# Experts: up weights against one tile of tokens' high and low parts, down weights unsplit in fp32, another order of the expert loop

### Which function is being tuned?

```python
def expert_block(args):
    tk, c = args
    hid = jax.nn.silu(jnp.einsum('td,edf->tef', tk, w1)) * jnp.einsum('td,edf->tef', tk, w3)
    hid = hid * c[:, :, None].astype(hid.dtype)
    return jnp.einsum('tef,efd->td', hid, w2)      # w1, w3: 1024 x 256 each; w2: 256 x 1024
```

### Which lines change?

The tokens' high and low parts lie side by side in one 128-column stationary tile, so that two passes (weights' high, weights' low) do what three did, and the low part's product with the weights' low part comes with it; the sums of the two 64-row halves are joined by a copy on ScalarE (low_half) and an addition on VectorE (join). The down product takes unsplit weights and unsplit hidden values in plain fp32, the hidden values padded with zeros to 128 columns. Down units are no longer split and their raw slot is freed by TensorE. Two raw slots are added (four lent instead of two), two more units are loaded and two more are split before the experts begin, and the order of the steps within a turn is changed on TensorE, VectorE and ScalarE.

```diff
--- before.py
+++ after.py
@@ -148,7 +148,7 @@
     x2_dram = nc.dram_tensor("x2_scratch", [SEQ, D], F32, kind="Internal").ap()
 
     NR, NS = 3, 2
-    LENT_RAW, LENT_SPLIT = 2, 3
+    LENT_RAW, LENT_SPLIT = 4, 2
     raw = sb("raw", [P, NR, UNIT])
     whi = sb("whi", [P, NS, UNIT], F32R)
     wlo = sb("wlo", [P, NS, UNIT], F32R)
@@ -347,25 +347,33 @@
     UNITS = len(units)
 
 
+    whole = {unit["down", n][0] for n in range(NE)}
+    to_split = [j for j in range(UNITS) if j not in whole]
     raw_slot, split_slot, raw_prior, split_prior = {}, {}, {}, {}
     raw_in, split_in = {}, {}
+    for q, j in enumerate(to_split):
+        q -= to_split.index(MOE) if j < TWO else to_split.index(TWO) - 1
+        split_slot[j] = q % NS if j < MOE or j >= TWO else q % (NS + LENT_SPLIT)
+        split_prior[j] = split_in.get(split_slot[j])
+        split_in[split_slot[j]] = j
     for j in range(UNITS):
         raw_slot[j] = j % NR if j < MOE + 2 else (j - MOE - 2) % (NR + LENT_RAW) if j < TWO else \
             (j - TWO) % NR if j < LATE else 0 if j < unit["g2a", 0][0] else (j - unit["g2a", 0][0]) % NR
-        split_slot[j] = j % NS if j < MOE else (j - MOE) % (NS + LENT_SPLIT) if j < TWO else (j - TWO + 1) % NS
-        raw_prior[j], split_prior[j] = raw_in.get(raw_slot[j]), split_in.get(split_slot[j])
-        raw_in[raw_slot[j]] = split_in[split_slot[j]] = j
+        raw_prior[j] = raw_in.get(raw_slot[j])
+        raw_in[raw_slot[j]] = j
 
     def raw_place(j):
         s = raw_slot[j]
-        return raw[:, s, :] if s < NR else T[:, BANK + UNIT * (s - NR):BANK + UNIT * (s - NR + 1)]
+        if s < NR:
+            return raw[:, s, :]
+        if s < NR + 2:
+            return y_plain[:, s - NR, HB:2 * HB, :].rearrange("p k n -> p (k n)")
+        return T[:, BANK + UNIT * (s - NR - 2):BANK + UNIT * (s - NR - 1)]
 
     def split_place(j):
         s = split_slot[j]
         if s < NS:
             return whi[:, s, :], wlo[:, s, :]
-        if s == NS + 2:
-            return tuple(a[:, HB:2 * HB, :].rearrange("p k n -> p (k n)") for a in (yhi, ylo))
         at = slice(HB * (s - NS), HB * (s - NS) + HB)
         return tuple(a[:, at, :].rearrange("p k n -> p (k n)") for a in (hthi, htlo))
 
@@ -433,10 +441,10 @@
     HF = W[:, 3, 0:BANK].rearrange("p (k n) -> p k n", k=KD)
     SG = W[0:CAP, 3, 512:512 + 2 * DE].rearrange("p (u n) -> p u n", u=2)
     HID = W[0:CAP, 3, 1024:1024 + 2 * DE].rearrange("p (u n) -> p u n", u=2)
-    GHI = yhi[:, 0:2, :].rearrange("p u (k n) -> p u k n", k=KD)
-    GLO = ylo[:, 0:2, :].rearrange("p u (k n) -> p u k n", k=KD)
-    HHI = yhi[:, 2, 0:4 * CAP].rearrange("p (u k n) -> p u k n", u=2, k=2)
-    HLO = ylo[:, 2, 0:4 * CAP].rearrange("p (u k n) -> p u k n", u=2, k=2)
+    G = yhi[:, 0:4, :].rearrange("p a n -> p (a n)").rearrange("p (u k n) -> p u k n", u=2, k=KD)
+    GHI, GLO = G[:, :, :, 0:CAP], G[:, :, :, CAP:2 * CAP]
+    HT = y_plain[:, 1, 0, :].rearrange("p (u k n) -> p u k n", u=2, k=2)
+    UPS = W[0:CAP, 1, D:D + 2 * BANK].rearrange("p (u n) -> p u n", u=2)
 
     w13 = W[:, 0:2, :].rearrange("p a n -> p (a n)").rearrange("p (j k f) -> p j k f", j=2, k=KD)
     wdn = W[:, 2, :].rearrange("p (k n) -> p k n", k=2)
@@ -773,7 +781,7 @@
         def hand_over(n):
             ps = fresh("hidden", n)
             pv = ps[:, 0:2 * CAP].rearrange("p (k n) -> p k n", k=2)
-            on.wait_ge(*ve["out", "up", n])
+            on.wait_ge(*ve["hidden", n])
             for k in range(2):
                 m = turn(pv[:, k, :], HID[:, n % 2, k::2])
             m.then_inc(*pe.mark("hidden", n))
@@ -789,37 +797,35 @@
                 on.wait_ge(*ve["tokens", n])
                 for k in range(HB):
                     kk = kh * HB + k
-                    m = passes(ps[0:CAP, :], GHI[:, u, kk, :], GLO[:, u, kk, :], wh[:, :, k, :], wl[:, :, k, :],
-                               kk == 0, kk == KD - 1)
+                    e.matmul(ps, G[:, u, kk, :], wh[:, :, k, :], start=kk == 0, stop=False)
+                    m = e.matmul(ps, G[:, u, kk, :], wl[:, :, k, :], start=False, stop=kk == KD - 1)
                 m.then_inc(*pe.mark("unit", j))
             pe.also("up", n)
             bank.filled(("up", n))
 
         def down(n):
             u, j = n % 2, unit["down", n][0]
-            wh, wl = (a.rearrange("p (k n) -> p k n", k=2) for a in split_place(j))
+            w = raw_place(j).rearrange("p (k n) -> p k n", k=2)
             for half in range(2):
-                bank.take(("down", n, half))
-            for half in range(2):
-                cols, key = slice(half * BANK, half * BANK + BANK), ("down", n, half)
-                on.wait_ge(*emptied(bank.before[key]))
-                on.wait_ge(*ve["lo", j])
-                on.wait_ge(*ve["out", "hidden", n])
+                cols = slice(half * BANK, half * BANK + BANK)
+                ps = fresh("down", n, half)
+                on.wait_ge(*raw_got[raw_slot[j]][j])
+                on.wait_ge(*ve["blank"])
+                on.wait_ge(*ac["out", "hidden", n])
                 for k in range(2):
-                    m = passes(PS[0:CAP, bank.of[key], :], HHI[:, u, k, :], HLO[:, u, k, :], wh[:, k, cols],
-                               wl[:, k, cols], k == 0, k == 1)
-                m.then_inc(*pe.mark(*key))
-                bank.filled(key)
+                    m = e.matmul(ps, HT[:, u, k, :], w[:, k, cols], start=k == 0, stop=k == 1)
+                m.then_inc(*pe.mark("down", n, half))
+                bank.filled(("down", n, half))
             pe.also("unit", j)
 
         bring(0)
         for n in range(NE + 1):
+            if n < NE:
+                up(n)
+            if n:
+                hand_over(n - 1)
             if n + 1 < NE:
                 bring(n + 1)
-            if n:
-                hand_over(n - 1)
-            if n < NE:
-                up(n)
             if n:
                 down(n - 1)
 
@@ -1137,7 +1143,7 @@
 
         def split():
 
-            j = next_unit[0]
+            j = to_split[next_unit[0]]
             next_unit[0] += 1
             hi, lo = split_place(j)
             on.wait_ge(*ac["hi", j])
@@ -1385,6 +1391,7 @@
 
 
         normalise("n2", g2)
+        split()
         on.wait_ge(*pe["logits"])
         e.tensor_copy(lgt, inside("logits")[0:NG + NE, :]).then_inc(*ve.mark("out", "logits"))
         on.wait_ge(*pe["lg"])
@@ -1539,6 +1547,8 @@
         e.tensor_copy(ov_ids[:, EXTRA:EXTRA + 1], incl[:, NE - 1:NE]).then_inc(*ve.mark("overflow"))
 
 
+        e.memset(HT[:, :, :, CAP:], 0.0).then_inc(*ve.mark("blank"))
+
         def bring(n):
             u = n % 2
             on.wait_ge(*pe["bring", n])
@@ -1549,36 +1559,31 @@
             on.wait_ge(*ac["tokens hi", n])
             tt(GLO[:, u], HF, as_f32(GHI[:, u]), SUB).then_inc(*ve.mark("tokens", n))
 
-        def hand_over(n):
+        def join(n):
             u = n % 2
-            on.wait_ge(*ac["hidden hi", n])
-            tt(HLO[:, u], inside("hidden", n)[:, 0:2 * CAP].rearrange("p (k n) -> p k n", k=2), as_f32(HHI[:, u]),
-               SUB).then_inc(*ve.mark("out", "hidden", n))
+            on.wait_ge(*ac["low half", n])
+            tt(UPS[:, u, :], UPS[:, u, :], inside("up", n)[0:CAP, :], ADD).then_inc(*ve.mark("out", "up", n))
 
         def hidden(n):
-            u, ps = n % 2, inside("up", n)
+            u = n % 2
             on.wait_ge(*ac["sigmoid", n])
-            tt(SG[:, u, :], SG[:, u, :], ps[0:CAP, 0:DE], MUL).then_inc(*ve.mark())
-            settle()
-            stt(HID[:, u, :], SG[:, u, :], info[:, 1, n:n + 1], ps[0:CAP, DE:2 * DE], MUL, MUL).then_inc(
-                *ve.mark("out", "up", n))
+            settle()
+            tt(SG[:, u, :], SG[:, u, :], UPS[:, u, 0:DE], MUL).then_inc(*ve.mark())
+            settle()
+            stt(HID[:, u, :], SG[:, u, :], info[:, 1, n:n + 1], UPS[:, u, DE:2 * DE], MUL, MUL).then_inc(
+                *ve.mark("hidden", n))
 
         bring(0)
-        for _ in range(LENT_SPLIT):
-            split()
-        for n in range(NE + 1):
+        for n in range(NE):
+            if n + 2 < NE:
+                split()
             if n + 1 < NE:
                 bring(n + 1)
-            if n:
-                hand_over(n - 1)
-            if 2 <= n < NE:
+            join(n)
+            if n + 2 < NE:
                 split()
-            if n < NE:
-                if next_unit[0] < TWO:
-                    split()
-                hidden(n)
-                if next_unit[0] < TWO:
-                    split()
+            hidden(n)
+        split()
         ve.also("experts")
         on.wait_ge(*pe["unit", TWO - 1])
         on.wait_ge(*ac["experts"])
@@ -1909,7 +1914,7 @@
         merge_second("u2b", 1, "merged2")
         for b in range(2):
             for _ in range(2):
-                if next_unit[0] < UNITS:
+                if next_unit[0] < len(to_split):
                     split()
             for c in range(HB):
```

(57 more changed lines are left out.)

### What does the profiler show before the change?

How to read it: one execution, slowest core, us unless ns; L and a number is a source line. 1 busy time by engine, 2 the same in 40 slices (tenths; PEclk the granted TensorE clock), 3 DMA queues, 4 the chain that set the end, 5 groups by cost and what they waited for, 6 DMA issues and landing times.

```text
span 1776.2 us, 17559 instructions
## 1 busy us (share of the span) xinstructions
PE 1540.5 (87%) x7159; PEld 1159.0 (65%) x7159; DVE 948.4 (53%) x1301; ACT 709.0 (40%) x1029; POOL 62.2 (3%) x64
## 2 busy tenths in 40 slices
PE   5999998879878963999999983999798898999999
PEld 4888876557556832555555542767686776678887
DVE  3443335844573535788888865665544545221334
ACT  4333143434343221666666652335221225652231
POOL 1000000000000001111101101000000000000000
PEclk9999999979888985999999995999796988999999
DMA  6422322022104422999999973311001003002241
GB/s 200 163 93 75 98 98 70 13 74 74 54 18 135 147 101 66 313 335 332 335 338 331 339 238 143 100 43 48 24 1 48 1 24 118 1 1 72 95 143 48
DMA packets 79179, 219.81 MB, mean 124 GB/s; under 512 B 8899, under 2 KB 10037, under 8 KB 74998
## 3 DMA queue, kind: packets, MB, share of 16 engines
q1 hardware_dynamic: 71670, 193.73, 32.3%
q0 software_dynamic: 4864, 16.52, 2.8%
q10 hardware_dynamic: 2560, 8.39, 1.3%
HBM read 197.91 MB, written 20.71 MB: 123 GB/s over the span
## 4 chain that ended last, share of the span: by engine, by line
PE 61%; DVE 25%; ACT 11%; issue 1%; DMA 1%; SPq 0%; POOL 0%; DVEq 0%; POOLq 0%; ACTq 0%
PE PS L502 15%; PE PS L504 14%; PE PS L503 14%; DVE wlo L1144 6%; DVE htlo L1144 5%; PE PS L920 4%; ACT whi L1936 3%; PE PS L499 3%; DVE ylo L1144 2%; PE PS L1069 2%; ACT yhi L1936 2%; ACT hthi L1936 2%; ACT work L1936 1%; PE PS L1060 1%; DVE work L1547 1%
## 5 line engine op out<-in xcount | busy, mean ns | idle before, releaser
L1144 DVE TENSOR_TENSOR wlo<-raw,whi 128x2048 fp32r<-128x2048 f32 x74 | 169.4, 2292 | 394.1 <-ACT whi L1936 394.1
L1936 ACT ACTIVATE whi<-raw 128x2048 fp32r<-128x2048 f32 x74 | 141.4, 1913 | 368.2 <-PE PS L504 367.1
L502 PE MATMUL PS<-whi,hthi 128*128 128x512 f32 x480 | 199.7, 416 | 9.9 <-ACT work L1936 6.4
L502 PE MATMUL PS<-hthi,whi 128*128 128x512 f32 x480 | 198.7, 414 | 5.3 <-ACT scratch L1936 3.1
L499 PE MATMUL PS<-consts,work 128*128 128x128 f32 (+1 forms) x652 | 102.2, 301 | 113.5 <-DVE work L1170 53.3
L504 PE MATMUL PS<-hthi,wlo 128*128 128x512 f32 x480 | 192.0, 400 | 0.0
L503 PE MATMUL PS<-htlo,whi 128*128 128x512 f32 x480 | 191.7, 399 | 0.0
L504 PE MATMUL PS<-whi,htlo 128*128 128x512 f32 x480 | 191.3, 399 | 0.0
L503 PE MATMUL PS<-wlo,hthi 128*128 128x512 f32 x480 | 191.0, 398 | 0.0
L499 PEld LDWEIGHTS PS<-consts,work 128*128 128x128 f32 (+1 forms) x652 | 86.1, 184 | 143.4 <-DVE work L1170 54.4
L1936 ACT ACTIVATE work<-PS 128x512 f32<-128x512 f32 (+3 forms) x204 | 103.2, 530 | 89.1 <-PE PS L984 51.9
(11 more groups left out here) (318 smaller groups left out, 2608.5 us busy)
## 6 DMA issues: line engine op xcount, KB each, us to landing
raw<-in_w_in SPq DMA_DIRECT2D x44, 1024.0 KB, 5.1
raw<-in_w SPq DMA_DIRECT2D x80, 512.0 KB, 5.8
scratch<-in_w SPq DMA_DIRECT2D x48, 512.0 KB
raw<-in_w SPq DMA_DIRECT2D x19, 1024.0 KB, 9.3
scratch<-in_w SPq DMA_DIRECT2D x13, 1024.0 KB
raw<-in_w_gate SPq DMA_DIRECT2D x8, 1024.0 KB, 5.1
raw<-in_w_out SPq DMA_DIRECT2D x8, 1024.0 KB, 8.1
y_scratch<-work ACTq DMA_DIRECT2D x32, 256.0 KB, 7.4
```

The source lines that it names most:

```text
L502: e.matmul(o, lh, rh, start=start, stop=False)
L1144: tt(lo, raw_place(j), as_f32(hi), SUB).then_inc(*ve.mark("lo", j))
L1936: return e.activation(o, i, f, bias=bias, scale=scale)
```

### How long did it take before?

| what | value |
| --- | --- |
| median time, 3 runs | 1774.49 us (1771.92 to 1778.41) |
| profiled execution, its own time | 1778.26 us |
| its span | 1776.2 us |
| busy: TensorE, VectorE, ScalarE | 87%, 53%, 40% |
| router and routing, no expert work (660 to 700 us) | TensorE busy 15.36 us of 40, DMA share 0.02 |
| experts, 780 to 820 us: TensorE, VectorE, ScalarE busy | 36.92, 34.12, 26.24 us of 40 |
| the same stretch: DMA share, rate | 0.98, 331 GB/s |
| the last expert's rows on their way out | from 1062.34 us |

### What was predicted before the run?

The prediction took VectorE and ScalarE alternating within each expert turn as the bound: plus 87 us for thirty turns, some 10 us back at start and end, plus 1 us for an early split, so plus 78 us, 1852 us (1815 to 1882 us).

### Did it help?

| | before | after |
| --- | --- | --- |
| median time | 1775.6 us (4 runs, 1771.92 to 1778.41) | 1859.66 us (4 runs, 1858.59 to 1864.38) |
| span of the profiled execution | 1776.2 us | 1857.6 us |
| one expert turn | 10.98 us | 13.88 us |
| DMA share and rate, 780 to 1060 us | 0.96, 325 GB/s | 0.76, 265 GB/s |
| the last expert's rows on their way out | 1062.34 us | 1148.87 us |

A forecast was written before the change was run, and what follows sets the result against it.

The forecast's parts named there:

- the waits at 3.3, 0.7 and 2.35 us: VectorE's idle times per expert turn: after gating, after the token product and after the addition; 6.4 us together.
- the work at 7.5 us: VectorE's work per expert turn: two splits of 2.28 us, two token steps, the addition and two gating steps.
- the turn at 13.9 us: Expert stage: VectorE's waits of 6.4 us and work of 7.5 us make a turn 2.9 us longer than before.
- Plus 87 us from thirty turns: Expert stage: the thirty turns that have splits each take 2.9 us longer, plus 87 us.
- Minus 10 us from the two turns without splits and from a start with two more units loaded: Ends of the expert stage: last two turns and a start with two more megabyte units loaded give back some 10 us.
- plus 1 us for a split ahead of the router's logits: Before the experts: the split put ahead of the router's logits costs 1 us.
- Plus 78 us in all: Whole kernel: the sum of the forecast's gains and losses, plus 78 us, giving 1852 us.
- The other side: Expert stage: alternation does not bind, transfers allow 10.8 us turns, kernel about 1748 us; chance 0.09 for faster by over 0.5%.
- the alternation: Expert turn: the new order makes VectorE and ScalarE wait for each other in alternation, for a 13.9 us turn.

### Why the kernel got slower, and how far the prediction held

The main cause: in the changed order VectorE and ScalarE work by turns instead of side by side, so that an expert takes 13.88 us instead of 10.98 us, although both engines have less to do. In each turn ScalarE began with the hand-over copy of the previous expert's hidden values, which VectorE made last in its own turn, behind its second split. VectorE then idled for 3.27 us until transposes, two copies and ScalarE's half of the first split were done, and for 2.28 us until ScalarE had made its sigmoid and its half of the second. With 0.69 us more for ScalarE's copy of the tokens and VectorE's own work of 7.5 us that is the turn. The prediction put the waits at 3.3, 0.7 and 2.35 us, the work at 7.5 us and the turn at 13.9 us: these terms held. Moving ScalarE's second split ahead of the sigmoid cut the second wait to 0.52 us and the kernel from 1859.66 to 1831.04 us; gating ahead of VectorE's second split gave 1833.32 us; leaving half of the down product out left the turn as it was (1857.42 us). So the order within the turn is shown to set it, and TensorE's work is shown not to, in this order. Each of the two moves gives back 26 to 29 of the 84 us and no more, since TensorE's 16 up passes, partly at half clock, come next, with turns of about 13 us. That the rest of the 84 us lies in the order too is read from the chain of waits: the new products in the old order were not measured.

Point by point:

- Plus 87 us from thirty turns. Confirmed for 28 of them: from the tokens of expert 2 (the start of their multiplication by g2) to those of expert 30 the trace has 306.27 us before (722.02 to 1028.29) and 389.27 us after (730.68 to 1119.95), plus 83.0 us, 2.96 us each. The first two turns were mis-sized: they took 19.18 us before (10.02 and 9.16, shorter than the later ones) and 28.40 us after (13.25 and 15.15), plus 9.2 us. In the very first turn ScalarE's new low-half copy, which stands ahead of its split, waited for 7.07 us until TensorE had made all 16 up passes, at a mean granted clock of 0.60, and VectorE waited for the split behind it for 8.77 us. With the split put ahead of this copy the first turn took 10.35 us. All thirty turns together cost 92.2 us.
- Minus 10 us from the two turns without splits and from a start with two more units loaded, plus 1 us for a split ahead of the router's logits. Also mis-sized: minus 5.7 us. The first tokens came 0.6 us earlier (702.84 us before, 702.28 us after), which shows no loss by the split ahead of the logits, and the units loaded early did not shorten the first turns. From the tokens of expert 30 to the last rows out it took 34.05 us before and 28.92 us after, minus 5.1 us; the end gave back no more because the fp32 down products of the last three experts stand in its chain, 5.17 us (partly at the lower clock) and twice 3.69 us. In all that is 92.2 - 0.6 - 5.1 = 86.5 us up to the last expert's rows, where 78 us were forecast.
- What made up for part of it was not forecast: from the last expert's rows to the end the trace has 713.9 us before and 708.7 us after. The work there is the same; over 450 us of it (from 1150 us before, from 1236.5 us after) the granted clock was 0.89 before and 0.91 after. Among the changed kernel and the six made from it, which share this part, it took from 707.7 us, at a granted clock of 0.92 in the same stretch, to 717.8 us, at 0.89. So these 5 us most likely go with the clock of the profiled execution and are luck, not an effect of the change.
- Plus 78 us in all: 84 us by the medians, 81.4 us by the spans. The prediction of 1852 us was 8 us low: the turn was right and the start and end were not.
- The other side, a turn of 10.8 us set by transfers if the alternation did not bind, was not reached in any order tried; the lowest time was 1831.04 us. The 1748 us given for it do not follow from its terms either: thirty turns shorter by 0.2 us and the 9 us of start and end make about 1760 us. With ScalarE's first split ahead of its hand-over and its low-half copy the kernel took 1895.6 us: the raw slot of a down unit is freed by the down product, which waits for the hand-over, which then waits for the split of the unit that comes into that slot. The prediction had not seen this loop. It needs neither full DMA engines (a share of 0.74) nor a full TensorE (busy for 71%), and it is what the hand-over's place in front protects against.

The page "FP8 and Floating Point Precision" of the Trainium skill, section "TensorE Precision Notes", says that true fp32 takes four passes through the array. The trace agrees: eight matmul records make the four fp32 down products of an expert and take 3.70 us at 2.4 GHz, 0.92 us a product, against 0.23 us for one pass of fp32r. With four products instead of twelve passes, the down step therefore grew on TensorE from 2.8 us, an estimate from twelve times 0.23 us, to 3.7 us, while its splits vanished from the other two.

### What carries over to other kernels?

Where two engines hand work to each other in program order, add up a turn along the hand-overs, not along each engine's busy time: a step that waits for the other engine's last step of a turn must not stand in front of the work that this engine could do ahead. But look first at what else hangs on that step. If a buffer is freed by it, moving it back can close a loop over the load that refills the buffer, and make things worse.

### What did the runs show of the hardware?

TensorE's clock made equal turns unequal: with VectorE's gating ahead of its second split, a turn of 11.67 us (912.12 to 923.79) at a granted clock of 1.00 was followed by one of 13.22 us (923.79 to 937.01) at 0.87, with the same instructions. Within one row of 16 up passes (901.05 to 906.58 us) the clock went from one level to the other and back: 0.23 us a pass where the granted clock was 1.00 and 0.43 us where it was 0.50. The page "TensorE: Matmul & The Clock Gate" of the Trainium skill, in Part 1, section "What's actually happening", gives 1.2 and 2.4 GHz as the two states of the clock gate; the two stretches above show just these.

With ScalarE's first split ahead of its hand-over copy, a megabyte of weights had landed 7.1 us after its buffer came free (913.52 to 920.58 us), although only 240 GB/s were moved from 780 to 1060 us. SyncE issues loads in order, so that the loads behind this one had waited for the same buffer: from 912.5 to 914.0 us the DMA engines moved nothing. A buffer's way round costs a latency that the mean rate does not show.
